# An eight-core diffusion trunk: squares of the norm issued among the residual writes, Ln and Exp for the reciprocal root, more scan tiles, one ring slot less

**Profile.** The page is one execution under the profiler, slowest core; times in us unless marked ns, Lnnn a source line. Parts: engine busy times, 40 slices in busy tenths (PEclk is TensorE's granted clock), DMA queues, the critical chain, the costliest instruction groups (busy, mean ns, idle before and its releaser), DMA issues.

```text
span 2078.5 us, 22493 instructions; the slowest of 8 cores (2071.4 to 2078.5 us)
## 1 busy us (share of the span) xinstructions
PE 1468.0 (71%) x7936; PEld 675.6 (33%) x7936; DVE 893.6 (43%) x988; ACT 663.4 (32%) x924; POOL 87.8 (4%) x117
## 2 busy tenths in 40 slices
PE   0656366999965534999958346699996553499993
PEld 0222122444422211444424112244442221144441
DVE  1434625433443554344452544444444355434444
ACT  2445413111144533311135361321114453331113
POOL 0000100000000000000010000000000000000000
PEclk9877678999987867999989677799998786799997
DMA  9633991788721572288842283168972147224202
GB/s 207 112 84 98 164 164 20 116 138 142 152 50 41 124 119 41 42 134 141 134 108 81 79 125 59 21 96 143 144 133 75 47 117 127 41 41 82 41 1 82
DMA packets 109485, 200.87 MB, mean 97 GB/s; under 512 B 11584, under 2 KB 21312, under 8 KB 109376
## 3 DMA queue, kind: packets, MB, share of 16 engines
q0 software_dynamic: 81936, 140.39, 43.4%
q1 hardware_dynamic: 27440, 59.04, 8.9%
HBM read 335.53 MB, written 4.26 MB: 163 GB/s over the span
## 4 chain that ended last, share of the span: by engine, by line
PE 65%; DVE 14%; ACT 10%; issue 6%; DMA 4%; ACTq 0%; DVEq 0%; POOL 0%; SPq 0%; POOLq 0%
PE ps L282 64%; DVE tA L343 3%; DMA ring<-w_mod 2%; ACT hT L351 2%; DVE tB L346 2%; DVE tH L447 2%; DMA ring<-w_out 2%; PE ps L315 2%; DVE xc L386 2%; ACT hT L334 1%; DVE tB L429 1%; DVE tF L429 1%; ACT tA L411 1%; ACT tE L405 1%; ACT mixB L364 1%
## 5 line engine op out<-in xcount | busy, mean ns | idle before, releaser
L282 PE MATMUL ps<-hT,ring 128*128 128x512 bf16 x3200 | 717.9, 388 | 230.4 <-ACT hT L351 157.0
L282 PEld LDWEIGHTS ps<-hT,ring 128*128 128x128 bf16 x3200 | 317.7, 100 | 628.2 <-issue 268.5
L608 DVE SCALAR_TENSOR_TENSOR x_sb<-ps,mods,x_sb 128x512 f32<-128x512 f32 x256 | 192.3, 751 | 254.0 <-PE ps L282 254.0
L282 PE MATMUL ps<-xrp,ring 128*128 128x512 bf16 x1024 | 222.3, 379 | 0.0
L282 PE MATMUL ps<-mixB,ring 128*128 128x512 bf16 x1024 | 222.3, 379 | 0.0
L588 ACT ACTIVATE tC<-ps 128x512 f32<-128x512 f32 x128 | 76.5, 597 | 399.2 <-PE ps L282 398.4
L282 PE MATMUL ps<-ring,mixB 128*128 128x512 bf16 x512 | 124.7, 406 | 109.2 <-ACT mixB L364 99.9
L334 ACT ACTIVATE hT<-x_sb 128x1024 bf16<-128x1024 f32 x72 | 72.2, 1048 | 346.9 <-DVE x_sb L608 201.9
L415 DVE TENSOR_TENSOR tC<-tA 128x1024 f32<-128x1024 f32 x16 | 19.6, 1226 | 342.3 <-ACT tA L411 342.3
L282 PEld LDWEIGHTS ps<-xrp,ring 128*128 128x128 bf16 x1024 | 99.7, 98 | 119.4
L282 PEld LDWEIGHTS ps<-mixB,ring 128*128 128x128 bf16 x1024 | 99.7, 98 | 119.4
(11 more groups left out here) (85 smaller groups left out, 1117.8 us busy)
## 6 DMA issues: line engine op xcount, KB each, us to landing
ring<-mlp_w POOLq DMA_DIRECT2D x32, 2048.0 KB, 17.9
ring<-w_mod POOLq DMA_DIRECT2D x24, 2048.0 KB, 27.1
ring<-pm SPq DMA_DIRECT2D x16, 2048.0 KB, 10.9
ring<-w_in POOLq DMA_DIRECT2D x8, 1536.0 KB, 23.6
ring<-cl SPq DMA_DIRECT2D x4, 2048.0 KB, 19.4
ring<-sln SPq DMA_DIRECT2D x4, 2048.0 KB, 9.6
ring<-w_out POOLq DMA_DIRECT2D x4, 2048.0 KB, 17.6
x_sb<-xT SPq DMA_DIRECT2D x1, 4096.0 KB, 25.9
```

The source lines that it names most:

```text
L282: ins = e.matmul(out_ap, l_, r_, start=(i == 0), stop=(i == n - 1))
L608: S.op("dve", lambda e, bank=bank, xs=xs, m=m: e.scalar_tensor_tensor(xs, ps[bank][:, :], modc(l, 5, m), xs, ALU.mult, ALU.add), r=[("ps", ...
```

**Starting point.**

| What | Before |
|---|---|
| time, median of 2 runs | 2081.55 us (2080.7 to 2082.4) |
| profiled execution | 2080.07 us; span of its slowest core 2078.5 us |
| spans of the 8 cores | 2071.4 to 2078.5 us, granted clock 0.863 to 0.870 |
| TensorE matmul busy | 1468.0 us (71%) |
| VectorE, ScalarE busy | 893.6 us (43%), 663.4 us (32%) |
| TensorE's wait for the last step of norms 0 to 7 (L351) | 157.0 us, 8 times |
| TensorE's wait for the squares (L334), ahead of the ones matmuls | 40.6 us, 8 times |
| TensorE's wait for the load of w_out | 11.4 us, once |
| one MLP block, 128 matmuls | 27.65 us |
| one modulation block, 64 matmuls | 1.58 us |
| DMA share, MLP stage of layer 0 (430 to 460 us) | 0.91 at 144 GB/s |

**Reference program.**

```python
def run_layer(x, cond, p, l, h0, grid_rows):
    mods = jax.nn.silu(cond) @ p['w_mod'][l] + p['b_mod'][l]      # six vectors of 1024
    sh1, sc1, g1, sh2, sc2, g2 = [mods[:, :, k] for k in range(N_MOD)]
    h = rms_norm(x, p['norm1_g'][l]) * (1.0 + sc1) + sh1
    out, st = mixer(h, p, l, h0, grid_rows)
    x = x + g1 * out
    h2 = rms_norm(x, p['norm2_g'][l]) * (1.0 + sc2) + sh2
    ff = jnp.square(jax.nn.relu(h2 @ p['mlp_w1'][l])) @ p['mlp_w2'][l]
    x = x + g2 * ff
    return x, st
...
def rms_norm(x, g):
    y = xf * lax.rsqrt(jnp.mean(xf * xf, axis=-1, keepdims=True) + EPS)
    return (y * g)
```

**Patch.** Squares for the norm after the output projection go into `mixB` and are issued after each chunk's residual write; those for the other norms still go into `hT`, issued inside the last MLP block. Square root and reciprocal become Ln (ScalarE) and Exp with scale -0.5 (ScalarE). The recurrence gets a second pair of its first two tiles in each direction (four tiles of 128 x 1024 float32), used by odd chunks. The ring has three slots.

```diff
-NSLOT = 4
+NSLOT = 3
...
+        tI = sb("tI", [128, T], F32)
+        tJ = sb("tJ", [128, T], F32)
+        tK = sb("tK", [128, T], F32)
+        tL = sb("tL", [128, T], F32)
...
-        def rms_norm_to_hT(l, which):
-            for c in range(8):
-                S.op("act", lambda e, c=c: e.activation(out=hT[:, c, :], in_=x_sb[:, c, :], func=AF.Square),
-                     r=[("x", c, 0), ("x", c, 1)], w=[("hT", c)])
+        def sq_buf(which, c):
+            if which == 1:
+                return mixB[:, c, :], ("mixB", c)
+            return hT[:, c, :], ("hT", c)
+
+        def norm_square(which, c):
+            ap, key = sq_buf(which, c)
+            S.op("act", lambda e, c=c, ap=ap: e.activation(out=ap, in_=x_sb[:, c, :], func=AF.Square),
+                 r=[("x", c, 0), ("x", c, 1)], w=[key])
+
+        def norm_finish(l, which):
             for h in range(2):
                 bank = S.next_bank()
...
                 S.op("act", lambda e, bank=bank, h=h: e.activation(
-                    out=tA[:, h * 512:(h + 1) * 512], in_=ps[bank][:, :], func=AF.Sqrt, scale=1.0 / D, bias=EPS),
+                    out=tA[:, h * 512:(h + 1) * 512], in_=ps[bank][:, :], func=AF.Ln, scale=1.0 / D, bias=EPS),
                     r=[("ps", bank)], w=[("tA", h)])
-            S.op("dve", lambda e: e.reciprocal(tA[:, :], tA[:, :]), r=[("tA", 0), ("tA", 1)], w=[("tA", 0), ("tA", 1)])
+            S.op("act", lambda e: e.activation(out=tA[:, :], in_=tA[:, :], func=AF.Exp, scale=-0.5),
+                 r=[("tA", 0), ("tA", 1)], w=[("tA", 0), ("tA", 1)])
...
-        TS = ((tA, tB, tC, tD, ("tA", "tB", "tC", "tD")), (tE, tF, tG, tH, ("tE", "tF", "tG", "tH")))
+        TSS = {
+            (0, 0): (tA, tB, tC, tD, ("tA", "tB", "tC", "tD")), (0, 1): (tI, tJ, tC, tD, ("tI", "tJ", "tC", "tD")),
+            (1, 0): (tE, tF, tG, tH, ("tE", "tF", "tG", "tH")), (1, 1): (tK, tL, tG, tH, ("tK", "tL", "tG", "tH")),
+        }
...
+            TS = (TSS[(0, j % 2)], TSS[(1, j % 2)])
...
-            rms_norm_to_hT(l, 0)
+            if l == 0:
+                for c in range(8):
+                    norm_square(0, c)
+            norm_finish(l, 0)
...
-            rms_norm_to_hT(l, 1)
+                norm_square(1, m)
+            norm_finish(l, 1)
...
+                    if tail is not None and h == 1:
+                        tail(m)
...
-            w2_phase(3)
+            w2_phase(3, tail=lambda m: norm_square(0 if l + 1 < nl else 2, m))
...
-        rms_norm_to_hT(nl - 1, 2)
+        norm_finish(nl - 1, 2)
```

More of the change, by code:

```diff
@@ L330, in compute_mods @@
                     r=[("mods", l, kk), ("pp",)], w=[("gmod", l, which)])
-        def rms_norm_to_hT(l, which):
-            for c in range(8):
-                S.op("act", lambda e, c=c: e.activation(out=hT[:, c, :], in_=x_sb[:, c, :], func=AF.Square),
-                     r=[("x", c, 0), ("x", c, 1)], w=[("hT", c)])
+        def sq_buf(which, c):
[7 more added lines that the diff above has]
+        def norm_finish(l, which):
             for h in range(2):
                 bank = S.next_bank()
-                mm_group(ps[bank][:, :], [(ones[:, :], hT[:, c, h * 512:(h + 1) * 512]) for c in range(8)],
-                         [("ones",)] + [("hT", c) for c in range(8)], bank)
+                mm_group(ps[bank][:, :], [(ones[:, :], sq_buf(which, c)[0][:, h * 512:(h + 1) * 512]) for c in range(8)],
+                         [("ones",)] + [sq_buf(which, c)[1] for c in range(8)], bank)
                 S.op("act", lambda e, bank=bank, h=h: e.activation(
-                    out=tA[:, h * 512:(h + 1) * 512], in_=ps[bank][:, :], func=AF.Sqrt, scale=1.0 / D, bias=EPS),
+                    out=tA[:, h * 512:(h + 1) * 512], in_=ps[bank][:, :], func=AF.Ln, scale=1.0 / D, bias=EPS),
                     r=[("ps", bank)], w=[("tA", h)])
-            S.op("dve", lambda e: e.reciprocal(tA[:, :], tA[:, :]), r=[("tA", 0), ("tA", 1)], w=[("tA", 0), ("tA", 1)])
+            S.op("act", lambda e: e.activation(out=tA[:, :], in_=tA[:, :], func=AF.Exp, scale=-0.5),
+                 r=[("tA", 0), ("tA", 1)], w=[("tA", 0), ("tA", 1)])
             for c in range(8):
@@ L594, in w1_phase, with w2_phase @@
                             r=[("ps", bank), (tk, h)], w=wk)
-            def w2_phase(q):
+            def w2_phase(q, tail=None):
                 advance(item_idx[("w2", l, q)])
```

**Estimate beforehand.** TensorE was taken to wait link by link for each norm between two matmul stages. Sum: 2081.5 - 27 - 42 + 13 + 4 = about 2029 us, range 2010 to 2056.

**After the run.** New time over old: 0.9721, so faster.

| What | Before | After |
|---|---|---|
| time, median over all runs | 2081.1 us (10 runs) | 2028.98 us (11 runs) |
| ratio to before | 1 | 0.9721, interval 0.9679 to 0.9763 |
| executions behind the ratio | 2079.3 to 2082.4 us | 2009.9 to 2039.9 us |
| profiled execution; spans of its 8 cores | 2080.07 us; 2071.4 to 2078.5 us | 2033.38 us; 2000.2 to 2030.2 us |
| TensorE's wait for the last step of norms 0 to 7 | 157.0 us | 111.3 us |

In some executions the cores of one half of the chip ran at a lower granted clock and took longer; the ratios leave these executions out, a median over all runs does not, and where few others are left the cores of the other half are compared. By the ratio the time after is 0.9721 x 2081.1 = 2023 us.

A forecast was written before the change was run, and what follows sets the result against it.

The forecast's parts named there:

- squares: Norm after the output projection: with another tile only the last square stays behind the last residual write, 27 us less.
- reciprocal: All nine norms: the 6.56 us reciprocal becomes an Exp of 1.25 us, perhaps plus a table load; 42 us less.
- tiles: Scan stage: doubled tiles give nothing, as ScalarE's in-order state copy after the second scan holds the next chunk's Tanh.
- ring in layer 0: Layer 0's full DMA queue: with three slots one more 2 MB block stands ahead of w_out, 13 us more.
- ring in the MLP stages: MLP stages with modulation blocks: two loads must land within 30.8 us, fitting by under 2 us; 4 us allowed.
- The prediction's rival: MLP stages: 3 us more landing in each of 18 blocks, plus exposed table load, gives 2086 us; no separate chance given.

**Why the prediction came out right, and where its sum did not.**

The main cause of the measured gain is the shorter chain in the nine norms. With the new norms and nothing else (four ring slots, one set of scan tiles) the kernel took 0.9645 of the time before, 2007 us; the whole change took 0.9721, 2023 us. So the norms took 74 us off and the ring gave 16 us back. The prediction was 2029 us, from -27 (squares), -42 (reciprocal), 0 (tiles), +13 (ring in layer 0) and +4 (ring in the MLP stages). It had the mechanism of the norms right and 5 us too small (69 against 74 us). Its two ring terms add up to 17 us against 16 measured, and that is luck: the 13 us were put on a place that cost nothing, and the place that was given 4 us cost all of it.

**The squares: right, the size in part by luck.** The prediction took the seven serial squares of 6.72 us out of four norms, 27 us, and held the moved squares of the other norms for worthless. With the squares moved alone the kernel took 2053.21 us, 28 us less. TensorE's wait for them fell from 40.6 to 17.5 us, 23 us: 5.8 us a norm and not 6.7, since a residual write of 0.75 us, which ran beside the first square before, now stands ahead of the last one. The norms behind the MLP keep 8.9 us of the 17.5 and gain nothing, as predicted. A part was not foreseen: the ones matmuls now follow the projection after 2.15 us instead of 7.92 us and run faster. TensorE's timeline at the norm behind layer 1's projection, core 1 of before and of after, shows it (start us, us, engine, line, operation, count, idle before):

```profile
797.44 3.15 PE L282 MATMUL ps<-hT,ones 128*128 128x512 bf16 x7 [7.92 <-ACT hT L334]
```
```profile
771.94 3.61 PE L286 MATMUL ps<-mixB,ones 128*128 128x512 bf16 x16 [2.15 <-ACT mixB L343]
```

The first seven, as far as the first view reaches, took 3.15 us, 450 ns each, and all sixteen 5.39 us; sixteen now take 3.61 us, 226 ns each. The granted clock was 0.50, the lower of its two levels (1.2 GHz), from 797.4 to 801 us before, and 1.00 (2.4 GHz) from 771.9 to 775.6 us after. That is 1.8 us, in four norms about 7 us. With the 23 us of waiting it makes 30; where 2 of them went was not followed.

**The reciprocal: right in kind, a little small.** The prediction put 42 us on it (36 to 48), with an Exp of 1.25 us and a table load that might come into the chain. The Exp took 1.06 us, and the load cost next to nothing. With Ln and Exp alone the kernel took 2035.18 us, 46 us less. TensorE's wait for the end of eight norms fell from 157.0 to 111.3 us, 5.7 us each; nine such are 51 us, and some 5 us come back. A part of that is seen behind the norm: 231 projection matmuls of layer 1 take 45.41 us on core 3 after the change, 44.71 us on core 7 before; the rest was not followed. A table load comes ahead of Ln in four of the nine norms; behind layer 0's output projection it is hidden under matmuls but for about 0.1 us. In the norm behind layer 0's MLP the chain goes from the ones matmuls to Ln in 0.1 us, without a load. The Trainium skill, "ScalarE: Activation LUTs", section "Table sets: the hidden batching unit", says that one set holds both ln and exp, so that one load serves both. The trace agrees: behind layer 0's output projection one load of 1.28 us ahead of Ln, none ahead of Exp.

**The scan tiles: right.** The prediction gave them nothing, since ScalarE works in order and its state copy behind the second scan holds the next Tanh. In the chain before, more than that copy (660.47 us) stands ahead of the Tanh (676.60 us): ScalarE's copies of other matmuls into `mixB` come between, the last at 674.68 us. In a pair of kernels that differ in the tiles alone the times were 2007.35 us with them and 2007.84 us without, and TensorE's wait for the mixer's copies 169.5 and 169.6 us.

**The ring in layer 0: wrong.** The step was that one more 2 MB block stands ahead of `w_out` and delays it by 13 us. TensorE's wait for `w_out` stayed at 10.9 us (core 3) and 11.4 us (core 1), against 11.4 us before. The block that was counted was ahead of `w_out` with four slots too: in either ring the same four modulation blocks and then `w_out` pass through engines that are full (1.08 at 162 GB/s). From the issue of the first of the four to the first matmul with `w_out` it took 69.6 us before (core 7) and 71.3 and 67.9 us after (cores 3 and 1). With three slots but without the modulation loads of layers 1 to 3, layer 0's loads as they were, the kernel took 2007.35 us, as with four slots (2007 us). The net cost of layer 0 is nothing that these runs can see.

**The ring in the MLP stages: mis-sized.** The step was that two loads fit a block with under 2 us to spare, so that 4 us were enough. The margin was seen, its size was not: the loss is 16 us, all of the ring's cost, since it goes when the modulation loads go. A median of landing times hid it. On core 1 the MLP blocks landed after 25.8 us and nothing waited; on core 3 three of them landed in layer 0 after 40.32, 30.11 and 28.69 us, and the last of these was only just late. The prediction's rival, that the margin is missing, was true of some loads: core 3 waited five times, 18.5 us in all, and not in all 18 blocks. The slowest core sets the time, so a margin of under 2 us was to be judged by the worst load of eight cores. There was little bandwidth to catch up with, either: two blocks of 2.1 MB in 29.2 us are 144 GB/s, and around core 3's first late block the engines were full at 137 GB/s (stretch, then busy time of PE, PEld, DVE, ACT and POOL, granted clock, DMA share, GB/s):

```profile
376.00:417.00 41.00, 29.10 (x193) 14.12 (x191) 12.41 (x19) 0.00 (x0) 2.70 (x4) 0.88 1.02 137
```

In the profiled execution the neighbours 2 and 3 lost most (ends at 2024.3 and 2030.2 us), 4 and 5 less (2013.5 and 2020.8 us), while 0, 1, 6 and 7 ended at 2000.2 to 2006.7 us. In the three other executions above 2025 us that count, 2 and 3 were again the last two. The Trainium skill, "HBM Reference", section "Specifications (TRN2)", says that the two cores of a pair share the bandwidth of their HBM. That the largest losses come on two neighbours agrees with it, but does not show that the shared bandwidth is the cause: no run here ran one core of a pair without the other.

**What stays open.** Three slots alone, with the old norms, gave 2087.71 us, 6 us over before, where I had expected 10 to 40. Why the loss is larger with the shorter norms was not settled, nor why cores 2 and 3 are the ones that lose most.

**What to carry to other kernels.**

Where an engine waits for a norm link by link, look which links need the tile that the stage before still reads, and which run on an engine that is slow at them: another tile and another engine were worth 28 and 46 us here, and the parts added up. SBUF that is taken from a prefetch ring has a price that a median does not show: ask how many loads must start and land within one stage, and hold the slowest load of the slowest core against that. Doubling a buffer pays only where the buffer is what is waited for; an engine that works in order may hold the next stage by an unrelated small copy.

**What the runs showed of the hardware.**

A late load is paid twice. TensorE's timeline on core 3 after the change, at the first late MLP block:

```profile
403.27 1.74 PE L319 MATMUL ps<-s_sb,ring 128*128 128x1 bf16 x64
416.91 3.57 PE L286 MATMUL ps<-hT,ring 128*128 128x512 bf16 x8 [11.90 <-DMA ring<-mlp_w]
```

After a wait of 11.90 us the first eight matmuls take 446 ns each. The granted clock, 1.00 in this stage on a core that does not wait, is 0.50 (the lower level, 1.2 GHz) from 417.0 to 420.6 us and 0.97 in the 3.4 us behind, 0.81 over 10 us (core 3):

```profile
417.00:427.00 10.00, 10.00 (x38) 4.06 (x38) 2.20 (x4) 2.39 (x4) 0.00 (x0) 0.81 1.08 159
427.00:447.00 20.00, 20.00 (x113) 9.34 (x112) 8.17 (x12) 6.74 (x12) 0.00 (x0) 1.00 0.37 63
```

The block takes 29.71 us instead of 27.65 us, 2.1 us on top of the wait. The second payment does not shrink with the wait: on core 5 a wait of 1.28 us was followed by a block of 29.47 us, 1.8 us more, at a granted clock of 0.50 from 474 to 476 us. The same effect the other way round made the ones matmuls faster where their wait became short (0.50 behind 7.92 us of waiting, 1.00 behind 2.15 us). The clock fell behind a wait of 1.28 us in one place and not behind 2.15 us in another, so the length of the wait alone does not tell it: ahead of the former TensorE ran 64 matmuls of one column, ahead of the latter the projection's, of 512 columns.
